# A hybrid decoder step: eight prompt tokens moved from the dense expert matmuls to the gathered rows

### What does this kernel compute?

```python
def peer(x, wq, subkeys, u, v):          # one block of tokens
    qh = (xb @ wq).reshape(PEER_BLOCK, PEER_HEADS, 2, PEER_DQ // 2)
    s1 = jnp.einsum('nhd,kd->nhk', qh[:, :, 0], subkeys[0])
    s2 = jnp.einsum('nhd,kd->nhk', qh[:, :, 1], subkeys[1])
    v1, i1 = lax.top_k(s1, PEER_TOPK)    # 16 of 128
    v2, i2 = lax.top_k(s2, PEER_TOPK)
    cand = (v1[..., :, None] + v2[..., None, :]).reshape(..., 256)
    sc, ci = lax.top_k(cand, PEER_TOPK)  # 16 of 256
    e = i1[ci // 16] * 128 + i2[ci % 16]
    g = jax.nn.softmax(sc, axis=-1)
    a = gelu(jnp.einsum('nd,nhkd->nhk', xb, u[e]))
    return jnp.einsum('nhk,nhkd->nd', g * a, v[e])
```

### What was edited?

TD falls from 320 to 312. The eight prompt tokens 312 to 319 are queried and scored in the tail lane, and are put beside the 8 samples in one group of 16 tokens. That group has one (head, token) pair on each of the 128 partitions and takes 16 steps (before: 64 pairs with half of the slots each on 128 partitions, 8 steps), so there are 208 steps and not 200. The indices and gates of the group are used as they were picked, and their way through DRAM at the start of the expert stage is gone. Arrays in DRAM and their tiles keep a width of 320 (TW) with zeroed padding, so the loads and stores of gelus and weights keep their size. The weight groups are 78, not 80; the last block of 32 tokens has 6 of them and is stored with stale padding, which meets a zero gelu and is not multiplied into the output.

```diff
-TD = 320
+TW = 320
+EX = 8
+XS = TS + EX
+TD = TW - EX
 HQ_ = P // 2
...
         if self.sample is not None:
-            nc.scalar.copy(self.q8[:, j, g, :], ps[:, b, self.sample:self.sample + TS])
-        nc.scalar.copy(self.qh[:, 2 * (g % 4) + j, g // 4, :], ps[:, b, self.half:self.half + HQ_])
+            nc.scalar.copy(self.q8[:, j, g, 0:TS], ps[:, b, self.sample:self.sample + TS])
+            nc.scalar.copy(self.q8[:, j, g, TS:XS], ps[:, b, 0:EX])
+        nh = min(HQ_, self.n - self.half)
+        nc.scalar.copy(self.qh[:, 2 * (g % 4) + j, g // 4, 0:nh], ps[:, b, self.half:self.half + nh])
         f = self.fulls[0]
         nc.scalar.copy(self.q[:, n, :], ps[:, b, f:f + P * len(self.fulls)]).then_inc(self.copied, 1)
...
-        lane = Lane(nc, a, c, I, x, h, mix, ps, "tail", (TD, N), DC + 2 * PH, (HQ_,), 0, HQ_ + P, M.qA, M.qhA, M.q8,
+        lane = Lane(nc, a, c, I, x, h, mix, ps, "tail", (TD, N), DC + 2 * PH, (EX + HQ_,), EX, EX + HQ_ + P, M.qA, M.qhA, M.q8,
...
+            nc.gpsimd.memset(M.qhB[:, :, :, HQ_ - EX:HQ_], 0.0).then_inc(s_qz, 1)
...
-                yield from pk.pick(dve, link, M.S8, se[2], M.gate8, M.ex, M.sm, TS * PH, 1)
-                number(fi[0:TS * PH, 0:PK], se[2][0:TS * PH])
-                link(nc.vector.tensor_copy(M.at8, fi[0:TS * PH, 0:PK]))
+                yield from pk.pick(dve, link, M.S8, se[2], M.gate8, M.ex, M.sm, XS * PH, 1)
+                number(fi[:, 0:PK], se[2])
+                link(nc.vector.tensor_copy(M.at8, fi[:, 0:PK]))
...
-    first = [0, P, P + HQ_, P + HQ_ + TS]
+    groups = [(LAST * P, P), (TW, HQ_), (TP, XS)]
+    first = [0, P, P + HQ_, P + HQ_ + PK]
     NGR = 3
     WB = 32
-    NWB = TD // WB
+    NWB = TW // WB
     NG = TD // GT
     W0 = 54
...
+    def blocks_to(g):
+
+        return NWB if g == NG else g * GT // WB
+
...
-            return pgate[:, s - first[2]:s - first[2] + CS]
+            return M.gate8.rearrange("p h k -> p (h k)")[:, s - first[2]:s - first[2] + CS]
...
-                    at = pidx[:, s - first[2]:s - first[2] + 1]
+                    at = M.at8[:, s - first[2]:s - first[2] + 1]
...
+            nc.gpsimd.memset(ge[:, :, TD:TW], 0.0).then_inc(s_gz, 1)
...
-            o = P * TS
-            pool.dma_start(slot_dram[0, 0:o].rearrange("(b k) -> b k", k=PK), M.at8.bitcast(F32)).then_inc(s_po, 16)
-            pool.dma_start(slot_dram[1, 0:o].rearrange("(b k) -> b k", k=PK),
-                           M.gate8[0:SL].rearrange("p h k -> p (h k)")).then_inc(s_po, 16)
-            pool.wait_ge(s_po, 32)
-            pool.dma_start(pidx[:, :].bitcast(F32), slot_dram[0, 0:o].rearrange("(p k) -> p k", k=TS)).then_inc(s_pd, 16)
-            pool.dma_start(pgate[:, :], slot_dram[1, 0:o].rearrange("(p k) -> p k", k=TS)).then_inc(s_pd, 16)
-            pool.wait_ge(s_pd, 32)
...
-                for b in range(g0 * GT // WB, g1 * GT // WB):
-                    sp.wait_ge(s_wc, (b + 1) * WB // GT)
+                for b in range(blocks_to(g0), blocks_to(g1)):
+                    sp.wait_ge(s_wc, min((b + 1) * WB // GT, NG))
                     sp.dma_start(W_dram[b], staged[:, b % 2].rearrange("p i n -> p (i n)")).then_inc(s_ws[b % 2], 16)
...
-                                            hidden_of(part_of[e])[:, e - parts[part_of[e]][0], :], start=(e == 0), stop=(e == E1 - 1))
+                                            hidden_of(part_of[e])[:, e - parts[part_of[e]][0], 0:TD], start=(e == 0), stop=(e == E1 - 1))
...
                                             c.ident[:, :] if g == 0 else spread[q][:, :], start=True, stop=True)
+                last = nc.tensor.matmul(y[:, m, TD:TW], acc[:, SAMPLE, m * P:(m + 1) * P], spread[XS][:, TS:XS],
+                                        start=True, stop=True)
...
+                nc.scalar.activation(ge[:, n % UR, 0:TD], y[:, bank(n), 0:TD], ACT.Gelu).then_inc(s_ge, 1)
+                if n == 1:
+                    act.wait_ge(s_gz, 1)
                 if n % 2:
                     act.wait_ge(s_ge, n + 1)
...
             for k in range(DC):
-                last = nc.vector.tensor_copy(hrep[:, k, :].rearrange("p (h b j) -> p h b j", h=PH, b=TS),
-                                             xn[:, k, TP:N].unsqueeze(1).unsqueeze(3).to_broadcast([P, PH, TS, 2]))
+                rows8 = hrep[:, k, :].rearrange("p (h b) -> p h b", h=PH)
+                nc.vector.tensor_copy(rows8[:, :, 0:TS], xn[:, k, TP:N].unsqueeze(1).to_broadcast([P, PH, TS]))
+                last = nc.vector.tensor_copy(rows8[:, :, TS:XS], xn[:, k, TD:TW].unsqueeze(1).to_broadcast([P, PH, EX]))
             last.then_inc(s_rep, 1)
             link(nc.vector.tensor_tensor(spread[HQ_][:, :], c.ident[:, 0:HQ_], c.ident[:, HQ_:P], ALU.add))
-            link(nc.vector.tensor_reduce(s8a[:, :, :], c.ident[:, :].rearrange("p (h b j) -> p h b j", h=PH, b=TS),
-                                         X, ALU.add))
-            link(nc.vector.tensor_reduce(spread[TS][:, :], s8a[:, :, :].rearrange("p h b -> p b h"), X, ALU.add))
+            link(nc.vector.tensor_reduce(spread[XS][:, :], c.ident[:, :].rearrange("p (h b) -> p b h", h=PH), X, ALU.add))
```

More of the change, by code:

```diff
@@ L1237, in score @@
             for j in range(2):
-                last = nc.tensor.matmul(ps[0:TS * PH, 2, j * P:(j + 1) * P], self.q8[:, j].rearrange("p h b -> p (h b)"),
+                last = nc.tensor.matmul(ps[0:XS * PH, 2, j * P:(j + 1) * P], self.q8[:, j].rearrange("p h b -> p (h b)"),
                                         sk[:, j, :], start=True, stop=True)
@@ L1293, in keep_sample @@
         act.wait_ge(self.scored, 4 * len(self.fulls) + 3)
-        self.nc.scalar.copy(S[:, :, :].rearrange("p a k -> p (a k)"), self.ps[0:TS * PH, 2, 0:2 * P]).then_inc(self.kept, 1)
+        self.nc.scalar.copy(S[:, :, :].rearrange("p a k -> p (a k)"), self.ps[0:XS * PH, 2, 0:2 * P]).then_inc(self.kept, 1)
 def views(t, sizes):
@@ L1522, in merge_head @@
             "pick_chain", "norm_chain", "gates_shifted", "gates_exp", "gates_made"))
+        s_qz = a.sem("hd_padding_zeroed")
         fi = a.sb("hd_index_f", [P, SLOT])
@@ L1548, in _ @@
                 lane.query(pe, n, M.ring)
+            pe.wait_ge(s_qz, 1)
             lane.score(pe)
@@ L1563, in _ @@
             lane.keep_half(act, M.S_low)
-            pk.exp(act, 2, se[2], M.ex, TS * PH, 1)
+            pk.exp(act, 2, se[2], M.ex, XS * PH, 1)
         @block.vector
@@ L1657, in select_slots, with experts @@
         yield
-def experts(nc, I, c, xn, x, scratch, attT, M, A_dram, W_dram, slot_dram, spent):
+def experts(nc, I, c, xn, x, scratch, attT, M, A_dram, W_dram, spent):
     UR, GT = 4, 4
@@ L1672, in experts @@
     SAMPLE = 2
-    SL = TS * PH
-    groups = [(LAST * P, P), (TD, HQ_), (TP, TS)]
-    first = [0, P, P + HQ_, P + HQ_ + TS]
+    groups = [(LAST * P, P), (TW, HQ_), (TP, XS)]
+    first = [0, P, P + HQ_, P + HQ_ + PK]
     NGR = 3
     WB = 32
-    NWB = TD // WB
+    NWB = TW // WB
     NG = TD // GT
@@ L1718, in experts @@
         acc = a.sb("gx_sum", [P, NGR, D])
-        pidx = a.sb("gx_pair_index", [P, TS], U32)
-        pgate = a.sb("gx_pair_gate", [P, TS])
         spread = {q: a.sb(f"gx_spread{q}", [P, q]) for _, q in groups[1:]}
@@ L1723, in experts @@
         A, B = (flat[:, i * 2 * GT * P:(i + 1) * 2 * GT * P].rearrange("p (q t n) -> p q t n", q=2, t=GT) for i in range(2))
-        st, small, rest, turned, rows3, dh = views(scratch, (2 * P * WB, EG * TD, 3 * PH * PK * 2 + 3 * 64, 3 * TD, 3 * 2 * D, 2 * STEPS))
+        st, small, rest, turned, rows3, dh = views(scratch, (2 * P * WB, EG * TW, 3 * PH * PK * 2 + 3 * 64, 3 * TW, 3 * 2 * D, 2 * STEPS))
         staged = st.rearrange("p (b i n) -> p b i n", b=2, n=WB)
         hrep = mixed(st[:, 0:DC * P], DC, P)
-        s8a = st[:, DC * P:DC * P + PH * TS].rearrange("p (h b) -> p h b", h=PH)
-        st_h, st_w, st_more = views(st, (EG * TD,) * 3)
+        st_h, st_w, st_more = views(st, (EG * TW,) * 3)
         H_at, w_at = [small, st_h], [st_more, st_w]
@@ L1732, in hidden_of @@
             e0, e1 = parts[g]
-            return H_at[g % 2][:, 0:(e1 - e0) * TD].rearrange("p (e n) -> p e n", n=TD)
+            return H_at[g % 2][:, 0:(e1 - e0) * TW].rearrange("p (e n) -> p e n", n=TW)
         def weights_of(g):
@@ L1737, in weights_of @@
             if g == 0:
-                return small[:, HEAD * TD:HEAD * TD + LATE * HEAD * WB].rearrange("p (k e n) -> p k e n", k=LATE, e=HEAD)
-            return w_at[g % 2][:, 0:(e1 - e0) * TD].rearrange("p (k e n) -> p k e n", k=NWB, n=WB)
+                return small[:, HEAD * TW:HEAD * TW + LATE * HEAD * WB].rearrange("p (k e n) -> p k e n", k=LATE, e=HEAD)
+            return w_at[g % 2][:, 0:(e1 - e0) * TW].rearrange("p (k e n) -> p k e n", k=NWB, n=WB)
         dots, hid = dh[:, 0:STEPS], dh[:, STEPS:2 * STEPS]
-        iT = mixed(turned, 3, TD)
+        iT = mixed(turned, 3, TW)
         se0, se1, seh = views(rest, (3 * PH * PK, 3 * PH * PK, 3 * 64))
@@ L1761, in experts @@
```

(28 more changed lines are left out.)

### Where does the old version spend its time?

One profiled execution on the slowest core, in us unless ns is written; L12 is line 12 of the kernel. 1 busy time (PEld: TensorE's weight loads), 2 busy tenths in 40 slices (PEclk: granted clock), 3 DMA queues, 4 the chain that ended last, 5 costly groups with the idle time before them and its releaser, 6 DMA issues. The chain is left out here.

```text
span 2225.1 us, 24726 instructions
## 1 busy us (share of the span) xinstructions
PE 2081.2 (94%) x8839; PEld 1564.6 (70%) x8839; DVE 1338.1 (60%) x2881; ACT 360.6 (16%) x745; POOL 554.8 (25%) x516
## 2 busy tenths in 40 slices
PE   6968999976999989999999999999699999999997
PEld 4755587753889967777777777777477777777786
DVE  2005487763554168699999999988635455454333
ACT  1001146641010111210112222221000000000011
POOL 1001100013000000233345555554434243443100
PEclk9988999987569999999999999999899999999998
DMA  3151311113232333588789999999999999999611
GB/s 132 38 92 54 114 63 52 38 45 108 95 139 76 125 103 105 173 309 290 291 320 379 400 405 395 398 404 408 399 376 345 369 371 382 394 348 358 223 58 62
DMA packets 168032, 513.81 MB, mean 231 GB/s; under 512 B 18421, under 2 KB 52861, under 8 KB 164326
## 3 DMA queue, kind: packets, MB, share of 16 engines
q1 hardware_dynamic: 93782, 273.61, 34.3%
q0 software_dynamic: 60288, 213.96, 25.3%
q10 hardware_dynamic: 13840, 24.66, 3.0%
HBM read 462.42 MB, written 49.74 MB: 230 GB/s over the span
## 5 line engine op out<-in xcount | busy, mean ns | idle before, releaser
L1955 PE MATMUL ex_ps<-proj,ring 128*128 128x320 f32 x2048 | 557.9, 436 | 20.9 <-DMA ring<-in_v 20.9
L1900 PE MATMUL ex_ps<-h,ring 128*128 128x320 f32 x2048 | 565.8, 433 | 2.3 <-PEq L1518 2.3
L1955 PEld LDWEIGHTS ex_ps<-proj,ring 128*128 128x128 f32 x2048 | 392.1, 192 | 186.3 <-DMA ring<-in_v 22.1
L1900 PEld LDWEIGHTS ex_ps<-h,ring 128*128 128x128 f32 x2048 | 384.1, 191 | 152.9 <-issue 3.5
L2131 DVE TENSOR_TENSOR proj<-proj 128x320 f32<-128x320 f32 x124 | 52.9, 488 | 252.1 <-DMA proj<-scratch_a 232.5
L2065 DVE SCALAR_TENSOR_TENSOR gx_sum<-proj,gx_sum 128x1024 f32<-128x1024 f32 x120 | 154.1, 1284 | 9.2 <-DVE gx_sum L2065 0.9
L2047 DVE CUSTOM_DVE_ANT_0 proj<-proj,gx_tokens 128x1024 f32<-128x1024 f32 x120 | 143.7, 1221 | 2.8 <-DMA proj<-in_u,at_last 2.5
L1802 POOL DMA_INDIRECT scores<-in_u,at_last x26 | 30.8, 1185 | 432.7 <-POOLq L1518 383.3
L1808 POOL DMA_INDIRECT proj<-in_v,at_last x76 | 105.2, 1384 | 84.2 <-DVE gx_sum L2065 68.3
L1802 POOL DMA_INDIRECT proj<-in_u,at_last x76 | 88.2, 1161 | 138.3 <-DVE proj L2047 125.8
L382 PE MATMUL gate_ps<-h,work 128*128 128x260 f32 x512 | 120.7, 390 | 0.0
(11 more groups left out here) (387 smaller groups left out, 2736.2 us busy)
## 6 DMA issues: line engine op xcount, KB each, us to landing
ring<-in_uT SPq DMA_DIRECT2D x128, 512.0 KB, 6.8
ring<-in_v SPq DMA_DIRECT2D x128, 512.0 KB, 6.9
scratch_a<-ex_gelu ACTq DMA_DIRECT2D x64, 320.0 KB, 7.2
scratch_w<-proj SPq DMA_DIRECT2D x10, 2048.0 KB, 11.7
proj<-scratch_a SPq DMA_DIRECT2D x15, 1280.0 KB, 10.0
proj<-scratch_w SPq DMA_DIRECT2D x15, 1280.0 KB, 11.4
work<-in_w_t SPq DMA_DIRECT2D x37, 512.0 KB, 3.5
ring<-in_w_q SPq DMA_DIRECT2D x32, 512.0 KB, 3.4
```

What stands on the lines that cost most here:

```text
L1900: last = nc.tensor.matmul(y[:, bank(n), 0:TD], u[:, n % UR, k, :], xn[:, k, 0:TD], start=(k == 0), stop=(k == DC - 1))
L1955: last = nc.tensor.matmul(y[:, m, 0:TD], ring[:, (E1 + e) % UR, m * P:(m + 1) * P], hidden_of(part_of[e])[:, e - parts[part_of[e]][0], :], ...
```

### What were the times without the change?

| | |
|---|---|
| time, median of 3 | 2226.55 us (2226.12 to 2232.08) |
| profiled execution, its own time | 2226.71 us |
| its span | 2225.1 us |
| granted TensorE clock, mean | 0.948 of full speed |
| PE busy | 2081.2 us, 94% |
| DVE busy | 1338.1 us, 60% |
| POOL busy | 554.8 us, 25% |
| ACT busy | 360.6 us, 16% |
| DMA | 513.81 MB, mean 231 GB/s |

### What did the forecast say?

The prediction took TensorE, through matmul columns, to bound the expert stage: 2226.5 - 27 (columns) - 2 (weight groups) + 1 (end) + 2 (v stage start) = 2200.5 us, range 2193 to 2214.

### Did it help?

The kernel needs nearly the same time, 0.27% more.

The kernel after takes 2232.07 us (median of 20 runs, 2227.7 to 2243.45), the kernel before 2227.56 us (median of 20, 2222.73 to 2232.66): ratio 1.0027, 95% interval 1.0018 to 1.0036. The ratios in this document are those on record for runs taken side by side, and differ by up to 0.001 from the quotient of the two medians (here 1.0020). The change was forecast to save 26 us and makes the kernel slower by 0.2 to 0.3%.

A forecast was written before the change was run, and what follows sets the result against it.

The forecast's parts named there:

- Columns bound TensorE in the u stage: Expert stage, u stage: TensorE sets the time, so eight columns less save 6.6 ns on each of 2048 matmuls.
- two weight groups: Expert stage: two weight groups less save about 2 us, estimated from the u stage's other matmuls.
- Columns bound TensorE in the v stage: V stage: TensorE-bound from 1640 us on; 6.6 ns less on each of 2048 matmuls, 27 us with the u stage.
- DMA has room for the added fetches, taken as a mean over the whole v stage: V stage: five more chunks, 10.5 MB, raise 347 GB/s to about 376, below the u stage's 396 without a TensorE wait.
- Neither is on the path while the v stage has VectorE slack: V stage: eight added gather steps, 8.4 MB of fetches and 20 us of VectorE in all, cost no time.
- A few us given back at the start of the v stage: Start of v stage: TensorE already waits 20.9 us for v tiles behind bulk loads; 2 us added in the sum.
- Head lane and tail lane cancel ahead of the u stage: Some 400 matmuls lose eight columns in the head lane (2.6 us), as many gain them in the tail lane (3 us).
- One us for the eight small matmuls at the end: End of the kernel: eight more small matmuls, taken as 1 us.
- The strongest way to be slower: V stage: DMA, not TensorE, paces it and v tiles come late all along; 30 us, about 2230 us; slower 0.05.

### Why was the prediction wrong?

The main cause: the eight more gather steps were spread unevenly over the v stage. In what follows a chunk is two gather steps (2.10 MB of fetches), and a part is eight v tiles, for which one load of gelus and one of weights are made. Three parts got four chunks. There a v tile came too late, TensorE waited 1.4, 8.2 and 10.5 us, and ran at the lower clock for some us behind the two long waits. With the chunks spread so that no part had four, and three of them run behind the last part, the same work took 2208.39 us against 2228.53 us of before (ratio 0.990), where the change as made has 1.0027. With all 51 chunks inside the stage but never four in a whole part it took 0.9962 of before; with fewer chunks in the stage but four in the same three parts, 1.0045.

Point by point:

- **Columns bound TensorE in the u stage: right.** The u stage was to lose 13.5 us by narrower matmuls and 2 us by two weight groups. It lost 13.6 us of these 15.5 (628.1 to 614.5 us), with 410 GB/s moved beside it (1200 to 1250 us). Two short waits are new in it, 0.85 us for a gelu and 0.40 us for VectorE.
- **Columns bound TensorE in the v stage: wrong as the kernel was scheduled.** The same 13.5 us were counted there, but the stage grew from 578.6 to 593.6 us. 22.8 us of it are more waits for v tiles (20.9 to 43.7 us), of them 2.7 at the start and 20.1 in the middle; about 13 us were saved by width; what is left, about 5 us, is slow clock behind the waits, of which 3.6 us can be read behind the two long waits in the middle. With the v stage's matmuls put back to 320 columns the kernel kept its ratio (1.0027): their saving was worth nothing. With no part of four and three chunks behind the last part it was there: the stage took 569.5 us, 9.1 less than before.
- **DMA has room for the added fetches, taken as a mean over the whole v stage: the step that failed.** The prediction took the mean rate of the v stage, 347 GB/s, added five chunks and got 376 GB/s, below the 396 GB/s that the u stage moves without a wait. The sum is itself loose: 10.5 MB over 485 us are 22 GB/s and make 369, and 376 comes out only when the stretch is taken 10 us shorter as well. But the averages hide what matters. The last 85 us have hardly any loads (238 GB/s from 2040 to 2125 us in the kernel before); up to there the rate was 369 already and became 387. And within the stage the demand goes in bursts: 380 GB/s in a part of the kernel before, 453 GB/s in a part of four chunks, where the engines gave 403. The u stage's 396 GB/s is no measure either: what decides is only whether the loads that TensorE waits for land before their turn. A v tile has 12.6 us for that. Behind the four chunks v tiles took 17.5 us (median) and the one that TensorE waited for 20.7 us; behind three chunks 8.1 us and 11.0 us. Each of the three late tiles is the first one behind the load of weights in its queue, and the last fetch of the four chunks came 0.0, 5.3 and 5.3 us after the load of gelus ahead of it was issued, for the waits of 1.4, 8.2 and 10.5 us. The Trainium skill, "DMA: Bandwidth & Descriptors", section "Queues, rings and completion order", says that each DMA engine takes turns between the queues that have work for it, a packet at a time. The shares in the trace agree, though they do not show the order of packets: behind the four chunks the gather's queue took 55% and the loads' queue 48% of the engines, behind three 33% and 71%.
- **"Neither is on the path while the v stage has VectorE slack": the slack was there and did not help.** VectorE is busy 213 of 400 us in the middle of the v stage. It runs the chunks in a burst as soon as a part's gelus land and then waits for the next, so the fetches come in bursts too. With the transfers of six steps left out and VectorE's work kept, the kernel took 2216.31 us (ratio 0.9937), so it was mostly the transfers that counted.
- **A few us given back at the start of the v stage: right.** The sum has 2 us for it, and the waits there grew by 2.7 us.
- **Head lane and tail lane cancel ahead of the u stage: not to be told.** The u stage began at 918.2 us before and 915.1 us after, and its start moves between 915 and 923 us over the eight profiles.
- **One us for the eight small matmuls at the end: too low.** The end grew by 3.1 us (100.2 to 103.3 us): 1.8 us up to the first matmul of the last stage, and 1.2 us because its first 32 matmuls, 8.94 us long before, took 10.14 us.
- **The strongest way to be slower had the right agent and nearly the right time** (2230 us, measured 2232), but as a slow supply all along the stage. It is three waits in three parts, with 640 matmuls in one piece between them, so the nearness of the time is luck. It got a small chance (0.05 for slower).

What stays open: that the wait comes from fetches that run on into the next loads of gelus and weights is read from the traces and no run tested it by itself. It agrees with two results that four chunks in a part do not explain. In the kernel before, with three parts of four chunks (ratio 1.0025), the last fetch came 0.5 and 1.6 us before the next load of gelus in the two parts without a wait, and 3.1 us after it in the one with a wait of 2.9 us. With one chunk of each part of four computed without its fetches, the last fetches still came 4.2 and 4.6 us after the next load, with waits of 3.2 and 2.5 us; but one that came 3.0 us after it made none. The length of a wait does not follow from that lateness alone. Of the 29 us forecast for the u and v stages together, the kernel with no part of four and three chunks behind the last has 22.5 (13.4 and 9.1); the profiles put the rest on 2.1 us more of waits at the start of the v stage, 1.4 us of new waits in the u stage, and small differences of slow clock and width, which were not measured apart.

### What carries over to other kernels?

Where a transfer stream is spread over a loop that TensorE runs, divide the bytes by the interval in which they are asked for (here eight tiles), not by the stage: an uneven floor division gave 390, 390 and then 453 GB/s against 403 that the engines gave. That sum warns but does not decide: parts with 441 GB/s went without a wait where their fetches ended before the next bulk load. Check every load that TensorE waits for against how long before its turn it is issued and what stands ahead of it in its queue, and put what is left over where the loads have ended. When work moves from the bound engine to one with slack, ask which shared resource both lean on: here both were fed by the same DMA engines at a share of 0.98.

### What did the runs show of the hardware?

- A wait of 8 us costs TensorE more than 8 us: the granted clock behind it was 0.55 over 3.7 us, and 1.00 again from 1850 us on. The Trainium skill, "TensorE: Matmul & The Clock Gate", Part 1, says that the gate knows two levels, 1.2 and 2.4 GHz, and falls back to the lower one when the array has been idle; the windows here agree. A short wait cost only itself: 640 matmuls took 168.27 us both behind a wait of 0.3 us and behind one of 1.4 us, but 169.90 us behind 8.2 us and 170.72 us behind 10.5 us. So a long wait cost 1.6 to 2.5 us on top.
- At equal rates the same DMA engines can starve TensorE or not: 387 GB/s from 1640 to 2040 us with 20 us of waits (the kernel after), and 387 GB/s with none (51 chunks, no part with four).
- A gather that takes half of the DMA engines did not by itself delay the 512 KB tiles of another queue; it did so with bulk loads queued ahead of them: 17.5 us to landing (median) with the gather at 55% behind loads of gelus and weights of 1280 KB each, 6.9 us with the gather at 51% and no such load issued.
